# Half of the input matrices of two channel tiles, formed on VectorE instead of GpSimd

## The chip, the cores and the metric

The kernel runs on one core of one Trainium2 chip. The metric is the device time of an execution in microseconds (us). A core has five engines with a queue each: TensorE (PE, its weight loads are listed as PEld), VectorE (DVE), ScalarE (ACT), GpSimd (POOL) and SyncE (SP, which starts the DMAs here). They run their queues in order and meet at semaphores.

## The reference

One layer on 512 tokens of width 1024 in float32: a mixer with three branches, then a mixture of 16 experts. The branches are window attention, a gated linear recurrence (with a convolution ahead of it) and a diagonal state-space layer run forward and backward. What matters here is the third. Each of its 32 groups has 16 channels and 64 complex states per direction:

```
bbar_r = sr[..., None] * b_re - si[..., None] * b_im
bbar_i = sr[..., None] * b_im + si[..., None] * b_re
bu_r = jnp.einsum('blgc,gnc->blgn', u, bbar_r)
bu_i = jnp.einsum('blgc,gnc->blgn', u, bbar_i)
_, _, hr, hi = lax.associative_scan(_complex_combine, (ar, ai, bu_r, bu_i), axis=1, reverse=reverse)
```

The state h follows h[l] = abar * h[l-1] + bu[l], forward and backward, and the output is a product of h with c.

## The kernel before

The sequence of 512 tokens is cut into 64 chunks of 8 (`L`, `NC`). Within a chunk the layer is a set of matrix products; only from chunk to chunk is there a scan. For that the kernel forms input matrices: for each channel tile `ct` (four of 128 channels, 4 pairs of groups each), direction `d` and position in the chunk, the complex product of a power of abar (`pw`) and bbar (`bb`). Each half, that is one direction of one tile, takes six instructions of 128x512 elements: two products into `tmpA` and `tmpB` and their difference (real part), two products and their sum (imaginary part), into `wn`. On GpSimd these are lines 669 to 674, each followed by a wait for itself (`link`).

`wn` holds one tile. TensorE turns it (`turn_input_matrices`, 16 transposes through line 804, four for each of four PSUM tiles that ScalarE empties on line 1320). A tile may be formed only when the one before it has been turned (wait on line 656).

What is in front of the experts follows an order written out by hand, the list `EARLY` (lines 103 to 109). Each engine goes through that list and does its own part of each step:

- ("P", key): TensorE multiplies a slab of 128 columns of `w_in` with the normalised tokens, 24 matmuls (lines 834 to 836). ScalarE empties the PSUM bank and rounds the slab after next into its high half `wh` (line 1228); VectorE forms the low half `wl` of the slab after next (`split_lo`, line 468). SyncE loads the slab two further on when a low half is done (`lo_done`).
- ("W", ct): TensorE turns the input matrices of a tile. ("U", ct), ("X", ct) and ("V", 0) are other turns.
- ("S", ct): TensorE forms the chunk inputs of a tile (line 934), VectorE copies them to `X` (line 1677).
- ("G", ct), ("H", ct): the recurrence of the second branch. ("H", ct) on VectorE is lines 1665 to 1671, with two scans.
- ("A", 0): the first scores and softmax.

The last part of the list reads: q0, V 0, W 2, H 3, q1, S 2, q2, W 3, q3, S 3, A 0. When the last chunk inputs are copied, GpSimd starts the scan over 62 chunks (lines 678 to 695), and after it forms the output matrices (lines 713 to 719), which TensorE needs for line 987. TensorE goes on with attention and the gates' projections meanwhile. The branches, the output projection and the experts follow.

Of the kernel before, what the change touches and what calls it, by code (L numbers as in the profile page):

```python
# [6 lines left out]
T, D = 512, 1024  # L7
P = 128
# [4 lines left out]
CT = BW // P  # L13
# [8 lines left out]
G, C, N = 32, 16, 64  # L22
L = 8
NC = T // L
GP = G // 2
# [57 lines left out]
def key_blocks(nb):  # L83
# [19 lines left out]
EARLY = [("P", ("xr", 0)), ("P", ("xr", 1)), ("P", ("xr", 2)), ("P", ("xr", 3)), ("C", 0), ("P", ("u", 0)),  # L103
# [6 lines left out]

# [83 lines left out]
def hybrid_block(nc, x, norm1_g, w_in, attn_sink, conv_w, conv_b, w_r, b_r, w_i, b_i, lam,  # L194
# [5 lines left out]
    MUL, ADD, SUB, MAX = ALU.mult, ALU.add, ALU.subtract, ALU.max  # L200
    BIG, TP, SC = plan()
# [4 lines left out]
    with ctx:  # L206
# [3 lines left out]
        def sem(name):  # L210
            return ctx.enter_context(nc.semaphore(name))

        def bc(ap, axis, n):

            a = ap.unsqueeze(axis)
            shape = list(a.shape)
            shape[axis] = n
            return a.broadcast_to(shape)
# [75 lines left out]

        wn = mix[:, 1024:3072].rearrange("p (d g m) -> p d g m", d=4, g=4)
        tmpA, tmpB = mix[:, 3072:3584], mix[:, 3584:4096]
        wt = late[:, 0:2048].rearrange("p (b d n) -> p b d n", b=4, d=4)
        sgate = act[:, :].rearrange("p (k t) -> p k t", k=KT)

# [86 lines left out]
        gate_used = sem("gate_used")  # L386
        yg_in = [sem(f"yg_in{t}") for t in range(NT)]
        wn_ready, scan_mul, scan_add = sem("wn_ready"), sem("scan_mul"), sem("scan_add")
        kx_part = sem("kx_part")
        bbd_zero, bbd_ready, cp_ready, kx_ready, mm_in = sem("bbd_zero"), sem("bbd_ready"), sem("cp_ready"), sem("kx_ready"), [sem("mm_in0"), sem("mm_in1")]  # L390
        glu_ready, x_again, x1_sq, x1_root, h2_ready, h2_out = sem("glu_ready"), sem("x_again"), sem("x1_sq"), sem("x1_root"), sem("h2_ready"), sem("h2_out")
        pool_pass, logits_done, eps_ready, x_turned = sem("pool_pass"), sem("logits_done"), sem("eps_ready"), sem("x_turned")
# [99 lines left out]
        def slab_last_job(key):  # L492

            if key[0] == "p":
                return BIG.index(("p", key[1], 2 * key[2] + 1))
            if key[0] == "wo":
                return BIG.index(("wo", NT - 1, key[1]))
            if key[0] == "z":
                return BIG.index(("z0", key[1]))
            return BIG.index(key)  # L500

        block = ctx.enter_context(nc.Block())

# [111 lines left out]
        def _(pool):  # L615
# [37 lines left out]
            for ct in range(CT):  # L653
                if ct:

                    pool.wait_ge(full["tp"], TP.index(("w", ct - 1, 3)) + 1)
                tv = [t.rearrange("p (g j c) -> p g j c", g=4, j=L) for t in (tmpA, tmpB)]
                for d in range(2):
                    cols = slice(d * GP + 4 * ct, d * GP + 4 * ct + 4)

                    def power(r):
                        rows = pw[:, r, L - 1::-1, cols] if d == 0 else pw[:, r, 0:L, cols]
                        return bc(rows.rearrange("p j g -> p g j"), 3, C)

                    def b_of(r):
                        return bc(bb[:, 2 * d + r, 4 * ct:4 * ct + 4, :], 2, L)

                    dst = [wn[:, 2 * d + r].rearrange("p g (j c) -> p g j c", j=L) for r in range(2)]
                    link(nc.gpsimd.tensor_tensor(tv[0], power(0), b_of(0), MUL))
                    link(nc.gpsimd.tensor_tensor(tv[1], power(1), b_of(1), MUL))  # L670
                    link(nc.gpsimd.tensor_tensor(dst[0], tv[0], tv[1], SUB))
                    link(nc.gpsimd.tensor_tensor(tv[0], power(0), b_of(1), MUL))
                    link(nc.gpsimd.tensor_tensor(tv[1], power(1), b_of(0), MUL))
                    nc.gpsimd.tensor_tensor(dst[1], tv[0], tv[1], ADD).then_inc(wn_ready, 1)
                    pool.wait_ge(wn_ready, 2 * ct + d + 1)

            pool.wait_ge(*emptied("sc", ("st", KT - 1)))
            with pool.Fori(1, NC - 1, 2) as s0:
# [121 lines left out]
        def _(pe):  # L800
# [112 lines left out]
                ins.then_inc(full["tp"], 1)  # L913

            def turn_input_matrices(ct):
                pe.wait_ge(wn_ready, 2 * ct + 2)
                for g4 in range(4):
                    bank = pe_bank(pe, "tp", ("w", ct, g4))
                    for q in range(4):
                        ins = turn(bank[:, q * P:(q + 1) * P], wn[:, q, g4, :])  # L920
                    ins.then_inc(full["tp"], 1)
# [560 lines left out]
        def _(dve):  # L1482
# [3 lines left out]
            def link(ins):  # L1486

                steps[0] += 1
                ins.then_inc(dve_step, 1)
                dve.wait_ge(dve_step, steps[0])  # L1490
# [157 lines left out]
            def c_out(_):  # L1648
                for r in range(2):
# [4 lines left out]
                        ins = nc.vector.tensor_copy(cc[rows, r], src)  # L1654
                    emptying("tp", ins)

            def lru_inputs(ct):

                dve.wait_ge(*emptied("big", ("lru", ct, 1, 1)))
                dve.wait_ge(conv_done, CT)  # L1660
                tt(l_i[:, :, :], l_i[:, :, :], bc(xcv[:, ct, :], 1, 2), MUL)
# [18 lines left out]
            def first_softmax(u):  # L1680
# [2 lines left out]
                softmax_max(u)  # L1683
                softmax_scale(u)

            work = {"P": rest_of, "C": c_out, "G": lru_inputs, "H": lru_scans,
                    "S": chunk_inputs_out, "A": first_softmax}
            for step, arg in EARLY:
                if step in work:
# [324 lines left out]
```

## Time and profile before

| | us |
|---|---|
| median of three runs | 819.98 (819.16 to 822.61) |
| the profiled execution | 825.36 |
| its span, as the rows count it | 823.7 |
| TensorE busy | 716.5 (87%) |
| VectorE busy | 409.1 (50%) |
| GpSimd busy | 352.8 (43%) |
| ScalarE busy | 331.3 (40%) |

All rows come from the one profiled execution; their times are us from the start of its span. A timeline row has start, duration, engine, line, operation, output and inputs, shape and count, and in brackets how long the engine was idle before it and what ended that. A row of the waits has who waited for whom, us in total, how many times, and the longest.

### The profile page before, as it was taken

Reading aid. Unit: us, or ns where it says so; the run is one execution under the profiler, and the core shown is the slowest. Engines: PE = TensorE matmul, PEld = TensorE weight load, DVE = VectorE, ACT = ScalarE, POOL = GpSimd, SP = SyncE. Lnnn points to the kernel's source line nnn. Section 1 sums busy time; section 2 is a strip of 40 time slices with the busy share of each in tenths; the row PEclk is TensorE's granted clock in tenths of the full one; section 3 lists DMA queues with packets and bytes.
Section 4 is the critical chain, followed back from the end, with each engine's and each line's share of the span. In section 5 each row is a group of like instructions: output and inputs, shape, how many; then the busy total and the mean of one; then the engine's idle time right before and its main releaser. Section 6 shows DMA issues by size and latency. Waiting matters only on the chain.

```text
span 823.7 us, 10101 instructions
## 1 busy us (share of the span) xinstructions
PE 716.5 (87%) x3458; PEld 483.6 (59%) x3458; DVE 409.1 (50%) x706; ACT 331.3 (40%) x496; POOL 352.8 (43%) x455
## 2 busy tenths in 40 slices
PE   2979899969999999699989999999857999999940
PEld 1866667657565656466767744355455777766620
DVE  3797745273545443362442013311564777766717
ACT  6427667723555541013223300022313566655503
POOL 3482846683777778978840200000051333332100
PEclk9998999988999999899999999999966999999995
DMA  7421121221022033142145382560139699999436
GB/s 232 102 77 50 54 77 42 65 77 49 25 77 59 19 76 77 51 103 77 29 101 128 88 302 70 157 233 26 66 106 310 217 333 338 311 329 343 142 133 261
DMA packets 113824, 111.54 MB, mean 135 GB/s; under 512 B 15707, under 2 KB 101879, under 8 KB 113720
## 3 DMA queue, kind: packets, MB, share of 16 engines
q1 hardware_dynamic: 104384, 99.10, 38.5%
q0 software_dynamic: 6288, 10.31, 3.8%
q10 hardware_dynamic: 3112, 1.61, 0.8%
q8 instruction: 24, 0.39, 0.2%
q14 instruction: 16, 0.13, 0.1%
HBM read 104.49 MB, written 12.66 MB: 142 GB/s over the span
## 4 chain that ended last, share of the span: by engine, by line
PE 58%; POOL 15%; issue 9%; DVE 6%; ACT 5%; DMA 3%; SPq 2%; POOLq 1%; ACTq 1%; DVEq 0%
PE big L824 8%; PE big L1074 7%; PE big L834 6%; PE big L1150 6%; PE big L836 5%; PE big L835 5%; PE tp L804 4%; POOL X L693 3%; PE sc L1127 3%; PE sc L1128 3%; PE sc L1129 3%; POOL X L689 3%; PE big L1009 2%; DMA r<-in_moe_w 2%; PE big L894 2%
## 5 line engine op out<-in xcount | busy, mean ns | idle before, releaser
L834 PE MATMUL big<-hnh,wh 128*128 128x512 f32 x336 | 139.1, 414 | 4.6 <-DVE wl L468 4.6
L835 PE MATMUL big<-hnl,wh 128*128 128x512 f32 x336 | 133.9, 398 | 0.0
L836 PE MATMUL big<-hnh,wl 128*128 128x512 f32 x336 | 133.9, 398 | 0.0
L468 DVE TENSOR_TENSOR wl<-wraw,wh 128x1024 fp32r<-128x1024 f32 x36 | 56.1, 1564 | 59.7 <-ACT wh L1228 58.5
L834 PEld LDWEIGHTS big<-hnh,wh 128*128 128x128 f32 x336 | 65.0, 193 | 27.3 <-issue 8.3
L836 PEld LDWEIGHTS big<-hnh,wl 128*128 128x128 f32 x336 | 64.9, 193 | 14.4
L835 PEld LDWEIGHTS big<-hnl,wh 128*128 128x128 f32 x336 | 65.0, 193 | 13.9 <-issue 1.0
L1150 PE MATMUL big<-r,late 128*128 128x512 f32 x128 | 58.0, 596 | 4.3 <-DMA r<-in_moe_w 2.8
L1074 PE MATMUL big<-wlate,mix 128*128 128x512 f32 x128 | 57.8, 597 | 1.8 <-DVE mix L1707 1.5
L1127 PE MATMUL sc<-w13h,xgTh 128*128 128x512 f32 x128 | 53.8, 421 | 6.0 <-DVE xgTl L1952 3.5
L824 PE MATMUL big<-act,wplain 128*128 128x512 f32 x128 | 57.6, 593 | 0.0
L756 POOL DMA_INDIRECT xrp<-hn_rows,idx x15 | 24.4, 1625 | 73.4 <-PE tp L804 68.2
L1128 PE MATMUL sc<-w13l,xgTh 128*128 128x512 f32 x128 | 52.1, 407 | 0.0
L1129 PE MATMUL sc<-w13h,xgTl 128*128 128x512 f32 x128 | 52.0, 406 | 0.0
L1914 DVE TENSOR_TENSOR w13l<-r,w13h 128x1024 fp32r<-128x1024 f32 x32 | 38.9, 1223 | 18.5 <-ACT w13h L1399 13.0
L1233 ACT ACTIVATE xrp<-big 128x512 f32<-128x512 f32 x21 | 12.5, 597 | 80.3 <-PE big L836 80.2
L1228 ACT ACTIVATE wh<-wraw 128x1024 fp32r<-128x1024 f32 x42 | 44.0, 1050 | 0.0
L765 POOL DMA_INDIRECT pair_rows<-U,idx x16 | 16.1, 1006 | 62.8 <-DVE U L1928 59.7
L1150 PEld LDWEIGHTS big<-r,late 128*128 128x128 f32 x128 | 23.1, 190 | 28.6 <-issue 27.0
L1399 ACT ACTIVATE w13h<-r 128x1024 fp32r<-128x1024 f32 x32 | 33.5, 1056 | 15.8 <-PE sc L1129 15.8
L685 POOL TENSOR_TENSOR late<-aa,X 128x64 f32<-128x64 f32 x62 | 24.1, 389 | 34.9 <-POOL X L693 20.5
L1074 PEld LDWEIGHTS big<-wlate,mix 128*128 128x128 f32 x128 | 23.2, 190 | 26.6 <-issue 23.9
(294 smaller groups left out, 1360.3 us busy)
## 6 DMA issues: line engine op xcount, KB each, us to landing
r<-in_moe_w SPq DMA_DIRECT2D x32, 1024.0 KB, 11.9
wraw<-in_w_in SPq DMA_DIRECT2D x38, 512.0 KB, 4.1
act<-in_moe_w SPq DMA_DIRECT2D x8, 1024.0 KB
h<-in_moe_w SPq DMA_DIRECT2D x8, 1024.0 KB, 11.0
wlate<-in_w_out SPq DMA_DIRECT2D x8, 512.0 KB, 4.1
r<-in_x SPq DMA_DIRECT2D x4, 512.0 KB, 6.3
wraw<-in_w_in SPq DMA_DIRECT2D x8, 256.0 KB, 3.5
wplain<-in_w_branch SPq DMA_DIRECT2D x4, 512.0 KB, 4.3
```

The source lines that it names most:

```text
L468: tensor_tensor(wl[:, m % 2, :], wraw[:, m % WR, :], wh[:, m % 2, :].bitcast(f32), SUB).then_inc(lo_done(m)[0], 1)
L824: ins = mmul(bank[:, :], w[:, k, :], rhs[:, k, :], start=(k == 0), stop=(k == ks - 1))
L834: mmul(bank[:, :], w[0][:, k, :], hnh[:, k, :], start=(k == 0), stop=False)
L835: mmul(bank[:, :], w[0][:, k, :], hnl[:, k, :], start=False, stop=False)
L836: ins = mmul(bank[:, :], w[1][:, k, :], hnh[:, k, :], start=False, stop=(k == KT - 1))
L1074: ins = mmul(bank[:, :], mixed[:, k, t * P:(t + 1) * P], w[:, k % 2, :], start=(k == 0), stop=(k == KT - 1))
L1127: mmul(bank, xgTh[:, h, k, :], w13h[:, :, k], start=(k == 0), stop=False)
L1128: mmul(bank, xgTh[:, h, k, :], w13l[:, :, k], start=False, stop=False)
L1129: ins = mmul(bank, xgTl[:, h, k, :], w13h[:, :, k], start=False, stop=(k == KT - 1))
L1150: ins = mmul(banks["big"][2 * h + q][:, :], hT[:, h, k, :], w[:, k, q * 512:(q + 1) * 512], start=(k == 0), stop=(k == 1))
L1228: fn(wh[:, m % 2, :], wraw[:, m % WR, :], ACT.Copy).then_inc(hi_ready, 1)
L1914: tt(w13l[:, :, KC_K * c:KC_K * (c + 1)], w13[slot][:, :, KC_K * c:KC_K * (c + 1)], w13h[:, :, KC_K * c:KC_K * (c + 1)].bitcast(f32), SUB) ...
```

## The change

For tiles 0 and 1 nothing changes. For tiles 2 and 3 GpSimd forms the forward half only. The six instructions of the backward half go to VectorE as a new step ("D", ct) of the order, which stands behind W 1 for tile 2 and behind W 2 for tile 3; on VectorE that is behind the split that belongs to the step "v" and behind the one that belongs to q0. VectorE waits there, as GpSimd does, until TensorE has turned the tile before. It uses two more buffers, `tmpG` and `tmpH`. TensorE's turns wait for both halves (`wn_ready` and a new semaphore `wn_back`).

```diff
-         ... ("H", 2), ("P", "v"), ("W", 1), ("U", 2), ("X", 3),
-         ("P", ("gr", 3)), ("U", 3), ("S", 1), ("G", 3), ("P", ("q", 0)), ("V", 0), ("W", 2), ("H", 3),
+         ... ("H", 2), ("P", "v"), ("W", 1), ("D", 2), ("U", 2), ("X", 3),
+         ("P", ("gr", 3)), ("U", 3), ("S", 1), ("G", 3), ("P", ("q", 0)), ("V", 0), ("W", 2), ("D", 3), ("H", 3),
...
+        tmpG, tmpH = r1[:, 11264:11776], r1[:, 11776:12288]
...
+        def wn_halves(ct):
+            return 2 * min(ct + 1, CT - 2) + max(ct + 3 - CT, 0)
+
+        def input_factors(d, ct):
+            cols = slice(d * GP + 4 * ct, d * GP + 4 * ct + 4)
+            def power(r):
+                rows = pw[:, r, L - 1::-1, cols] if d == 0 else pw[:, r, 0:L, cols]
+                return bc(rows.rearrange("p j g -> p g j"), 3, C)
+            def b_of(r):
+                return bc(bb[:, 2 * d + r, 4 * ct:4 * ct + 4, :], 2, L)
+            dst = [wn[:, 2 * d + r].rearrange("p g (j c) -> p g j c", j=L) for r in range(2)]
+            return power, b_of, dst
...
-                for d in range(2):
+                for d in range(2 if ct < CT - 2 else 1):
+                    power, b_of, dst = input_factors(d, ct)
...
-                    pool.wait_ge(wn_ready, 2 * ct + d + 1)
+                    pool.wait_ge(wn_ready, wn_halves(ct) - 1 + d if ct < CT - 2 else wn_halves(ct))
...
-                pe.wait_ge(wn_ready, 2 * ct + 2)
+                pe.wait_ge(wn_ready, wn_halves(ct))
+                if ct >= CT - 2:
+                    pe.wait_ge(wn_back, ct + 3 - CT)
...
+            def input_matrices_back(ct):
+                dve.wait_ge(full["tp"], TP.index(("w", ct - 1, 3)) + 1)
+                tv = [t.rearrange("p (g j c) -> p g j c", g=4, j=L) for t in (tmpG, tmpH)]
+                power, b_of, dst = input_factors(1, ct)
+                tt(tv[0], power(0), b_of(0), MUL)
+                link(tt(tv[1], power(1), b_of(1), MUL))
+                link(tt(dst[0], tv[0], tv[1], SUB))
+                tt(tv[0], power(0), b_of(1), MUL)
+                link(tt(tv[1], power(1), b_of(0), MUL))
+                link(tt(dst[1], tv[0], tv[1], ADD))
+                dve.nop().then_inc(wn_back, 1)
```

## Rows read from the trace of the kernel before

**Rows 1.** The page, part 4: the chain that ended last, by engine.
```profile
PE 58%; POOL 15%; issue 9%; DVE 6%; ACT 5%; DMA 3%; SPq 2%; POOLq 1%; ACTq 1%; DVEq 0%
```

**Rows 2.** The waits, 130 to 200 us.
```profile
POOL late L685 <- DVE X L1677: 14.4, 1, 14.4
...
PE tp L804 <- POOL mix L674: 7.6, 1, 7.6
```

**Rows 3.** The timeline of GpSimd, 130 to 200 us.
```profile
162.50 1.11 POOL L669 TENSOR_TENSOR mix<-pw,bb 128x512 f32<-128x512 f32 x1 [5.94 <-PE tp L804]
...
172.51 1.91 POOL L669 TENSOR_TENSOR mix<-pw,bb 128x512 f32<-128x512 f32 x1
174.50 1.43 POOL L670 TENSOR_TENSOR mix<-pw,bb 128x512 f32<-128x512 f32 x1
176.01 1.59 POOL L671 TENSOR_TENSOR mix<-mix 128x512 f32<-128x512 f32 x1
...
180.91 2.12 POOL L674 TENSOR_TENSOR mix<-mix 128x512 f32<-128x512 f32 x1
197.40 0.35 POOL L685 TENSOR_TENSOR late<-aa,X 128x64 f32<-128x64 f32 x1 [14.37 <-DVE X L1677]
```

**Rows 4.** The timeline of TensorE, 130 to 200 us.
```profile
135.12 1.03 PE L804 MATMUL tp<-cst,mix 128*128 128x128 f32 x8
137.40 1.15 PE L804 MATMUL tp<-cst,mix 128*128 128x128 f32 x8 [1.25 <-ACT late L1320]
...
169.78 0.50 PE L834 MATMUL big<-hnh,wh 128*128 128x512 f32 x1
...
183.08 3.83 PE L804 MATMUL tp<-cst,mix 128*128 128x128 f32 x16 [7.57 <-POOL mix L674]
186.56 0.78 PE L834 MATMUL big<-hnh,wh 128*128 128x512 f32 x1
...
192.96 2.09 PE L934 MATMUL sc<-U,late 128*64 128x64 f32 x64
```

**Rows 5.** The waits, 300 to 420 us.
```profile
PE sc L987 <- POOL r L719: 7.4, 2, 7.2
```

**Rows 6.** The timeline of VectorE, 130 to 200 us.
```profile
132.92 1.22 DVE L1665 SCALAR_TENSOR_TENSOR r<-r 128x1024 f32<-128x1024 f32 x1 [1.52 <-ACT r L1294]
...
139.15 2.13 DVE L468 TENSOR_TENSOR wl<-wraw,wh 128x1024 fp32r<-128x1024 f32 x1
147.94 1.68 DVE L468 TENSOR_TENSOR wl<-wraw,wh 128x1024 fp32r<-128x1024 f32 x1 [6.66 <-ACT wh L1228]
...
159.85 1.23 DVE L468 TENSOR_TENSOR wl<-wraw,wh 128x1024 fp32r<-128x1024 f32 x1 [4.44 <-ACT wh L1228]
...
173.55 1.42 DVE L1669 TENSOR_TENSOR r<-r 128x512 f32<-128x512 f32 x1
175.00 1.47 DVE L1671 TENSOR_TENSOR act<-act,r 128x512 f32<-128x512 f32 x1
176.40 2.29 DVE L468 TENSOR_TENSOR wl<-wraw,wh 128x1024 fp32r<-128x1024 f32 x1
```

**Rows 7.** Busy time by stretch: engines in us, then granted clock, DMA share, GB/s.
```profile
130.00:140.00 10.00, 8.46 (x52) 6.73 (x50) 8.31 (x10) 6.91 (x11) 2.54 (x2) 1.00 0.24 52
183.00:187.00 4.00, 3.92 (x17) 3.54 (x18) 0.00 (x0) 1.84 (x4) 0.03 (x1) 0.50 0.86 261
```

**Rows 8.** The timeline of ScalarE, 130 to 200 us.
```profile
193.56 1.05 ACT L1228 ACTIVATE wh<-wraw 128x1024 fp32r<-128x1024 f32 x1
```

**Rows 9.** The slab buffer `wraw`, 150 to 215 us: its loads from issue to landing.
```profile
DMA to landing us min/median/max: 3.3/3.8/4.3
```

**Rows 10.** The timeline of VectorE, 36 to 50 us.
```profile
40.72 0.69 DVE L1576 TENSOR_TENSOR bb<-mix 128x512 f32<-128x512 f32 x1
41.44 2.76 DVE L1574 TENSOR_TENSOR mix<-r,mix 128x512 f32<-128x512 f32 x1
```

**Rows 11.** The timeline of GpSimd, 28 to 62 us.
```profile
41.12 2.54 POOL L468 TENSOR_TENSOR wl<-wraw,wh 128x1024 fp32r<-128x1024 f32 x1 [0.31 <-ACT wh L1228]
```

More of the change, by code:

```diff
@@ L388, in hybrid_block @@
         wn_ready, scan_mul, scan_add = sem("wn_ready"), sem("scan_mul"), sem("scan_add")
-        kx_part = sem("kx_part")
+        kx_part, wn_back = sem("kx_part"), sem("wn_back")
         bbd_zero, bbd_ready, cp_ready, kx_ready, mm_in = sem("bbd_zero"), sem("bbd_ready"), sem("cp_ready"), sem("kx_ready"), [sem("mm_in0"), sem("mm_in1")]
@@ L657, in _ @@
                 tv = [t.rearrange("p (g j c) -> p g j c", g=4, j=L) for t in (tmpA, tmpB)]
-                for d in range(2):
[L659 to L668, printed above, removed]
+                for d in range(2 if ct < CT - 2 else 1):
+                    power, b_of, dst = input_factors(d, ct)
                     link(nc.gpsimd.tensor_tensor(tv[0], power(0), b_of(0), MUL))
@@ L1684, in first_softmax @@
                 softmax_scale(u)
-            work = {"P": rest_of, "C": c_out, "G": lru_inputs, "H": lru_scans,
+            work = {"P": rest_of, "C": c_out, "D": input_matrices_back, "G": lru_inputs, "H": lru_scans,
                     "S": chunk_inputs_out, "A": first_softmax}
```

2 rows, old and new, of the table EARLY are left out of this document.

## The prediction, made before the changed kernel was run

> **What bounds the kernel now.** I read the page's chain of work first: TensorE carries 58% of the span and GpSimd 15% [rows 1]. So TensorE is the resource that is used up, but for a good while somebody else decides when it may go on, and the change is about GpSimd. The next view is the waits of the stretch 130 to 200 us, in which the input matrices of the last two channel tiles are formed. TensorE has one wait there for GpSimd's line 674, the last instruction of a half, and it takes 7.6 us. The other line to see is GpSimd's own: it waits 14.4 us for VectorE's copy on line 1677 before the scan begins [rows 2]. Only one wait for line 674 is counted, so of the two last tiles only one is late. The timelines say which.
>
> On GpSimd [rows 3] tile 3 may start only when tile 2 is turned, at 162.50; its forward half ends and its backward half begins at 172.51, and the last instruction begins at 180.91 and ends at 183.0. On TensorE [rows 4] the turns of tile 3 start at 183.08 after 7.57 us of waiting, so the block of 24 matmuls for slab q2, which is next before them, ends at 175.51. Slab q3 starts at 186.56, the last chunk inputs (line 934) at 192.96. From these VectorE copies, and the scan starts on GpSimd at 197.40 [rows 3].
>
> The gap counts to the end of the kernel only if what follows is tied to it. The scan and then the forming of the output matrices run one after the other on GpSimd, until TensorE's line 987, which waits 7.2 us for line 719 of GpSimd in one instance [rows 5]. So GpSimd's chain, which starts with the scan, still sets the pace some 150 us on, and TensorE's attention work starts from the same q3. Both move together when q3 moves.
>
> **The change, part by part.** The sum is made on the profiled execution (825.36 us, span 823.7), which lies 0.65% above the median of 819.98. I take the difference over unchanged.
>
> (a) Tile 2, GpSimd. Six instructions go. TensorE reaches the turns of tile 2 without a wait for GpSimd today, so this half gains nothing by itself.
>
> (b) Tile 2, VectorE. The step stands behind the split that starts at 139.15 and ends at 141.28; the next split starts at 147.94, after 6.66 us of waiting for ScalarE [rows 6]. Six products and sums of 128x512 go into this hole. GpSimd is forming its forward half then, so each VectorE instruction takes turns with one of GpSimd. No row shows these six on VectorE. The nearest are the two of 128x512 at 173.55 and 175.00, which begin 1.45 and 1.40 us apart from the next, while GpSimd's begin 1.51 us apart (174.50 to 176.01), or 1.67 with the longer 1.59 us of the one that forms the result [rows 3, 6]. I take 4 x 1.51 + 2 x 1.67 = 9.4 us for all six as a pair, and so VectorE is done at about 150.5 or somewhat before. Queued behind the six are the split at 147.94 (slab q1), the copy of tile 1's chunk inputs and a product for the recurrent scans; all are pushed by some 2 to 3 us. q1 is multiplied only after the turns of tile 2, which end just before GpSimd's 162.50, over 10 us behind that split, and the copy frees banks that are wanted after q1. Cost: nothing, as long as the delay stays under those 10 us.
>
> (c) Tile 3, GpSimd. Now the forward half alone, from 162.50, beside VectorE: 9.4 us, so it is done at 171.9. TensorE comes at 175.5. The 7.57 us of waiting is gone with 3.6 us to spare.
>
> (d) Tile 3, VectorE. This is where the new limit is. The step stands behind the split of slab q2 (159.85) and waits for TensorE's turns of tile 2, that is until about 162.4. Queued behind it are the recurrent scans of the last tile (lines 1665 to 1671) and then the split of slab q3, without which TensorE can't start q3. Today the scans and that split end at 178.69 (176.40 + 2.29) [rows 6], hidden behind TensorE's wait. Afterwards: 162.4 + 9.4 = 171.8 for the six; then the scan step with GpSimd idle, 139.15 - 132.92 = 6.23 us as tile 2's took [rows 6]; then the split, in the 1.23 us that the one at 159.85 took beside an idle GpSimd, where it takes 2.29 now. The added wait on TensorE and VectorE's closing semaphore step stand behind 171.8 and ahead of nothing that is due. Sum: 171.8 + 6.2 + 1.2 = 179.2.
>
> (e) TensorE. The turns of tile 3 start at 175.5. Tile 1's turns, which also follow a projection without a gap, took from 135.12 to 138.55 [rows 4] (137.40 + 1.15), 3.4 us, so TensorE would be ready for q3 at 178.9. The split comes at 179.2. q3 starts at 179.2 instead of 186.56: 7.4 us earlier.
>
> (f) The clock. After the 7.57 us of waiting the granted clock in the stretch 183 to 187 is 0.50, the lower level of 1.2 GHz; with the short waits of 130 to 140 it is 1.00 [rows 7]. q3 took 186.56 to 192.96, 6.40 us, where q2 took 169.78 to 175.51, 5.73. Without the wait in front I expect the full clock: another 0.67 us.
>
> Sum: 7.4 + 0.7 = 8.1 us earlier for the last chunk inputs, the copy, the scan and the first scores. 819.98 - 8.1 = 811.9; I say 812.
>
> **What could take it back.** The split of q3 releases the load of the slab after next. That release hardly moves (178.69 to 179.2), while ScalarE's rounding of this slab, at 193.56 today [rows 8], moves to about 185.4. Loads of this buffer land in 3.3 to 4.3 us [rows 9], so by 183.5: 1.9 us to spare. It costs nothing below a landing time of 6.2 us.
>
> **Bounds of the unknown price.** What six VectorE instructions take beside GpSimd is the only term that isn't shown. From below: alone, such an instruction takes 0.69 us (40.72) [rows 10], so 4.1 us; then TensorE's own 178.9 decides, and it is 0.3 us more gain. From above: where VectorE's instructions have twice the columns, GpSimd's begin 1.99 us apart (172.51 to 174.50) [rows 3]. Six pairs of 2.0 are 12.0 us: VectorE is done at 174.4, q3 may start at 181.8, 4.7 us earlier, or 5.4 with the clock. GpSimd would be done at 174.5, still ahead of TensorE. I take 1.51 because those instructions have the same 512 columns on both engines.
>
> The way the two engines get in each other's way shows at 41.44: a VectorE instruction of 128x512 took 2.76 us against 0.69 at 40.72 [rows 10]; on GpSimd one of 128x1024 had begun at 41.12 and ran until 43.66 [rows 11]. The Trainium skill (SBUF — State Buffer, section "Who interferes with whom") says that a VectorE instruction with two inputs in SBUF and a GpSimd instruction that reads SBUF exclude each other, the first one holding the port for the whole instruction. These rows agree with that. Taken to the letter it speaks against this change, and what it would make of the time is the first rival below.
>
> **The rivals.**
> 1. Full turns. Every pair costs both durations in full: 1.11 (the GpSimd instruction at 162.50 [rows 3]) + 0.69 [rows 10] = 1.80 us. Six are 10.8 us; VectorE is done at 173.2, q3 starts at 180.6, 6.0 us earlier, 6.6 with the clock: 813.4. For it: one engine does stand still while the other works. Against it: pairs of this size began 1.45 to 1.51 us apart, so the starts and ends of the instructions overlap. The 2.0 us bound belongs to this case too (814.6 to 815.3).
> 2. The gain is given back by the weights. If the load released at 179.2 lands late, ScalarE's rounding, VectorE's split and behind it the copy of the last chunk inputs wait, and with them the scan. Each us over a landing of 6.2 is a us lost; from 10.2 us on less than 4.1 us of the gain are left: 816 to 820. Against it: the longest landing of this buffer was 4.3 us.
> 3. Slower than before: VectorE becomes the bound. If the six of tile 3 took so long that the split of q3 came after 186.56, the step would cost more than the wait it removes. The point is 186.6 - 7.4 - 162.4 = 16.8 us for the six, 2.8 us each; from there 6 us are lost for each us of an instruction, and at 3.5 us each the kernel stands at 824. For it: an instruction of 2.76 us exists [rows 10]. Against it: it met a GpSimd instruction of twice the columns [rows 11], and here GpSimd has only 512 columns to hold it up.
> 4. The change does nothing: tile 3's turns wait as long as before, now for VectorE. That would need the step to start late. Nothing in front of it in VectorE's queue waits past 161.1, so I give this no chance of its own; what is left of it is in rival 2's figure.
>
> **Chances and range.** Forecast (810 to 813): 0.66. Rival 1 (813 to 816): 0.17. Rival 2 and small give-backs of other kinds (816 to 824): 0.12. Rival 3 (over 824): 0.05. About 0.5%, 4.1 us, is what a measurement of this kernel can tell from no change. Faster by more: forecast, rival 1: 0.83. Within: 0.12. Slower: 0.05. For the range, the upper bound of the unknown price gives 815.3 and about half of the three runs' spread of 3.45 us lies on either side of the forecast: 810 to 816.
>
> **What would show it.** Right: TensorE's wait for line 674 in this stretch is gone; the turns of tile 3 start within 0.5 us of the end of q2, near 175.5; the six VectorE instructions of tile 3 begin about 1.5 us apart from 162.4 on; q3 waits for the split of VectorE, if at all, for under 1 us and runs in about 5.7 us at a granted clock near 1.00; the scan starts near 189.3, and the TensorE wait for line 719 is still there, about as long. Wrong: a new TensorE wait for VectorE of several us in front of q3 (rival 1 or 3), a VectorE split that waits for ScalarE and a weight load at 185 (rival 2), or a scan that starts 8 us earlier in a kernel that ends less than 6 us earlier, which would say that what follows isn't tied to it as I read it.

## The result, and the profile after

| | before | after |
|---|---|---|
| median, us, on the same chip | 820.87 (10 runs, 818.85 to 822.96) | 809.22 (9 runs, 807.06 to 813.40) |
| ratio | | 0.9862 (0.9839 to 0.9885) |
| the profiled execution, us | 825.36 | 813.23 |
| its span, us | 823.7 | 811.6 |

The kernel is 1.4% faster, 11.7 us between the medians; forecast were 8.1. The time of 809.2 lies 0.8 us below the range of 810 to 816. Each ratio, here and below, is formed from fast runs alone and isn't the quotient of the two medians beside it.

Line numbers have moved: TensorE's 804, 834, 934, 987 are now 814, 844, 946, 999; GpSimd's 669 to 674, 685, 719 are 679 to 684, 695, 729; VectorE's 468 and 1677 are 469 and 1702, its recurrent scans 1690 to 1696. The new six are 1674 to 1679.

The chain of work that ended last, by engine, answers to [rows 1]: GpSimd's share has gone from 15% to 10%.

```profile
PE 61%; POOL 10%; issue 9%; DVE 8%; ACT 4%; DMA 3%; SPq 1%; POOLq 1%; ACTq 1%; DVEq 0%
```

The waits of the changed kernel, 130 to 193 us, answer to [rows 2]: who waited for whom, us in total, times, longest.

```profile
POOL mix L679 <- PE tp L814: 21.2, 2, 13.8
POOL late L695 <- DVE X L1702: 17.5, 1, 17.5
...
PE big L844 <- DVE wl L469: 0.6, 1, 0.6
```

TensorE's 7.6 us for the last instruction of a half is gone. What has come is 0.6 us for VectorE's split ahead of q3. GpSimd now waits 17.5 us ahead of the scan where it waited 14.4: it has slack, and the scan still starts earlier.

The timeline of GpSimd in the changed kernel answers to [rows 3]; three rows like those around them are left out.

```profile
162.74 1.56 POOL L679 TENSOR_TENSOR mix<-pw,bb 128x512 f32<-128x512 f32 x1 [13.84 <-PE tp L814]
164.37 1.45 POOL L680 TENSOR_TENSOR mix<-pw,bb 128x512 f32<-128x512 f32 x1
...
170.62 1.62 POOL L684 TENSOR_TENSOR mix<-mix 128x512 f32<-128x512 f32 x1
189.72 0.35 POOL L695 TENSOR_TENSOR late<-aa,X 128x64 f32<-128x64 f32 x1 [17.48 <-DVE X L1702]
```

The timeline of VectorE in the changed kernel answers to [rows 6].

```profile
160.08 1.23 DVE L469 TENSOR_TENSOR wl<-wraw,wh 128x1024 fp32r<-128x1024 f32 x1 [4.79 <-ACT wh L1240]
162.63 0.69 DVE L1674 TENSOR_TENSOR r<-pw,bb 128x512 f32<-128x512 f32 x1 [1.32 <-PE tp L814]
163.24 1.60 DVE L1675 TENSOR_TENSOR r<-pw,bb 128x512 f32<-128x512 f32 x1
164.87 1.49 DVE L1676 TENSOR_TENSOR mix<-r 128x512 f32<-128x512 f32 x1
166.40 1.66 DVE L1677 TENSOR_TENSOR r<-pw,bb 128x512 f32<-128x512 f32 x1
167.98 1.59 DVE L1678 TENSOR_TENSOR r<-pw,bb 128x512 f32<-128x512 f32 x1
169.61 1.49 DVE L1679 TENSOR_TENSOR mix<-r 128x512 f32<-128x512 f32 x1
171.25 2.08 DVE L1690 SCALAR_TENSOR_TENSOR r<-r 128x1024 f32<-128x1024 f32 x1 [0.15 <-DVE mix L1679]
...
178.33 1.22 DVE L469 TENSOR_TENSOR wl<-wraw,wh 128x1024 fp32r<-128x1024 f32 x1
```

The six begin at 162.63 and end at 171.10, 8.5 us. The first one takes 0.69; GpSimd's first, which starts 0.11 us behind it, is the one that takes longer (1.56 instead of 1.11 [rows 3]). After it the starts lie 1.53 to 1.63 apart, in step with GpSimd's 1.51 to 1.69. The first instruction behind them (2.08) still overlaps GpSimd's last one, which ends at 172.24.

The timeline of TensorE in the changed kernel answers to [rows 4], its last row to [rows 5].

```profile
175.59 1.03 PE L814 MATMUL tp<-cst,mix 128*128 128x128 f32 x8
177.87 1.14 PE L814 MATMUL tp<-cst,mix 128*128 128x128 f32 x8 [1.25 <-ACT late L1332]
...
179.60 0.50 PE L844 MATMUL big<-hnh,wh 128*128 128x512 f32 x1 [0.58 <-DVE wl L469]
...
185.28 2.08 PE L946 MATMUL sc<-U,late 128*64 128x64 f32 x64
...
337.01 1.94 PE L999 MATMUL sc<-r,xrp 128*32 128x128 f32 x32 [7.19 <-POOL r L729]
```

Busy time by stretch in the changed kernel: the turns of tile 3, q3, and what follows. Columns: stretch, length, busy us and count of PE, PEld, DVE, ACT, POOL, then the granted clock, DMA share, GB/s. It answers to [rows 7], where the stretch of 183 to 187, at 0.50, holds the turns and the first 0.4 us of q3.

```profile
175.60:179.60 4.00, 2.17 (x17) 1.62 (x15) 3.93 (x6) 3.56 (x6) 0.00 (x0) 1.00 0.00 0
179.60:185.30 5.70, 5.70 (x26) 4.44 (x26) 2.28 (x3) 0.05 (x1) 0.00 (x0) 1.00 0.64 183
```

The same for the whole of q3 in the kernel before, at 0.88:

```profile
186.56:192.96 6.40, 6.40 (x27) 4.96 (x25) 0.00 (x0) 0.73 (x2) 0.00 (x0) 0.88 0.01 5
```

Up to here the forecast holds. The scan starts 7.68 us earlier; the span is 12.1 shorter. So 4.4 us lie behind the scan, where the two kernels have the same instructions. I cut both profiles at five events behind it: the scan starts; the last output matrix is formed; GpSimd issues its first DMA behind the branch; the 64 matmuls that gather the expert tokens start, and end. Busy time by these stretches in the changed kernel:

```profile
189.72:413.23 223.51, 208.88 (x1052) 138.10 (x1052) 104.12 (x236) 80.32 (x141) 177.42 (x304) 0.98 0.24 63
413.23:455.90 42.67, 42.66 (x334) 33.42 (x333) 10.08 (x20) 13.80 (x17) 0.00 (x1) 1.00 0.33 82
455.90:596.52 140.62, 128.55 (x388) 64.86 (x386) 38.39 (x111) 25.52 (x47) 14.41 (x18) 0.97 0.45 147
596.52:606.28 9.76, 9.76 (x64) 9.57 (x64) 6.86 (x15) 0.00 (x0) 4.89 (x6) 0.75 0.23 68
606.28:811.60 205.32, 166.00 (x665) 115.49 (x664) 131.27 (x162) 102.84 (x144) 47.61 (x44) 0.90 0.80 274
```

The same stretches of the kernel before:

```profile
197.40:420.52 223.12, 208.27 (x1045) 137.38 (x1045) 104.27 (x236) 80.36 (x141) 177.31 (x304) 0.97 0.24 63
420.52:464.76 44.24, 44.24 (x341) 34.74 (x340) 10.09 (x20) 13.80 (x17) 0.00 (x1) 1.00 0.32 79
464.76:605.38 140.62, 128.55 (x388) 64.86 (x386) 38.40 (x111) 25.52 (x47) 14.38 (x18) 0.97 0.45 147
605.38:615.62 10.24, 10.24 (x64) 10.05 (x64) 6.85 (x15) 0.00 (x0) 4.88 (x6) 0.71 0.25 76
615.62:823.70 208.08, 167.00 (x664) 115.79 (x664) 131.24 (x162) 102.74 (x144) 47.55 (x44) 0.91 0.79 270
```

The differences are +0.4, -1.6, 0.0, -0.5 and -2.8 us. Is this part of the change, or does it differ from one execution to the next?

### The profile page after: what moved, and what is told of

Read it like the earlier page. It is cut to its first block, busy times and chain, and to the rows that moved or that the text cites. A ratio compares the mean times of both kernels' runs of the same rounds, so it can differ in the third digit from the quotient of the medians.

```text
span 811.6 us, 10103 instructions
## 1 busy us (share of the span) xinstructions
PE 712.0 (88%) x3458; PEld 480.4 (59%) x3458; DVE 419.3 (52%) x718; ACT 331.0 (41%) x496; POOL 334.9 (41%) x443
## 3 DMA queue, kind: packets, MB, share of 16 engines
q10 hardware_dynamic: 3112, 1.61, 0.8%
## 4 chain that ended last, share of the span: by engine, by line
PE 61%; POOL 10%; issue 9%; DVE 8%; ACT 4%; DMA 3%; SPq 1%; POOLq 1%; ACTq 1%; DVEq 0%
PE big L834 9%; PE big L1086 7%; PE big L844 6%; PE big L1162 6%; PE big L846 6%; PE big L845 6%; PE tp L814 4%; POOL X L703 3%; PE sc L1139 3%; PE sc L1141 3%; PE sc L1140 3%; POOL X L699 3%; DMA r<-in_moe_w 2%; PE big L1021 2%; PE big L904 2%
## 5 line engine op out<-in xcount | busy, mean ns | idle before, releaser
L469 DVE TENSOR_TENSOR wl<-wraw,wh 128x1024 fp32r<-128x1024 f32 x36 | 53.8, 1500 | 44.6 <-ACT wh L1240 43.3
L834 PEld LDWEIGHTS big<-act,wplain 128*128 128x128 f32 x128 | 24.1, 189 | 24.6 <-issue 23.4
```

What stands on the lines that cost most here:

```text
L469: tensor_tensor(wl[:, m % 2, :], wraw[:, m % WR, :], wh[:, m % 2, :].bitcast(f32), SUB).then_inc(lo_done(m)[0], 1)
L834: ins = mmul(bank[:, :], w[:, k, :], rhs[:, k, :], start=(k == 0), stop=(k == ks - 1))
```

## The experiments

Two theories stand against each other. By the sum, the wait is worth its own length and 0.7 us of clock at q3, and the rest is scatter between executions. By the clock, short waits of TensorE cost a second time: low-clock stretches, far behind the wait too, go away with it. In the recorded expectations A and L are theories by the sum, F is the one by the clock; P and H are explained where they stand. The first group of runs takes the change apart, the second sets waits and fills them, the third repeats the two kernels. All times in the table are medians in us; "before" is the kernel before on the same chip. Three runs of one execution each stand in the text only.

| run | this | before | ratio (95%) | scan starts | from then to the end of the span |
|---|---|---|---|---|---|
| tile 3's half alone | 811.20 | 822.81 | 0.9863 (0.9836 to 0.9890) | 190.61 | 621.6 |
| tile 2's half alone | 823.10 | 822.81 | 0.9996 (0.9974 to 1.0019) | 197.88 | 624.0 |
| split ahead of the scans | 812.46 | 822.81 | 0.9876 (0.9855 to 0.9896) | 188.43 | 621.5 |
| six twice | 819.32 | 821.64 | 0.9987 (0.9960 to 1.0014) | 194.28 | 621.2 |
| wait filled, in before | 820.23 | 821.64 | 1.0002 (0.9969 to 1.0035) | 194.93 | 622.2 |
| late wait filled, in before | 816.52 | 821.64 | 0.9947 (0.9914 to 0.9981) | 194.54 | 616.9 |
| two waits filled, in after | 815.43 | 819.15 | 0.9953 (0.9925 to 0.9982) | 189.78 | 628.3 |
| before, again | 822.41 | 822.81 | 0.9998 (0.9975 to 1.0021) | 196.65 | 622.3 |
| before, a third time | 821.80 | 821.17 | 1.0018 (0.9978 to 1.0057) | 198.32 | 616.0 |
| after, again | 810.58 | 821.64 | 0.9892 (0.9851 to 0.9932) | 189.13 | 619.8 |
| after, a third time | 811.73 | 821.17 | 0.9895 (0.9859 to 0.9931) | 187.79 | 621.7 |
| after, a fourth time | 807.81 | 821.17 | 0.9865 (0.9821 to 0.9909) | 189.00 | 617.1 |

**One half each.** Tile 3 alone, and tile 2 alone (`BACK = [2]` and D 3 taken out instead):

```diff
+BACK = [3]
-         ... ("P", "v"), ("W", 1), ("D", 2), ("U", 2), ("X", 3),
+         ... ("P", "v"), ("W", 1), ("U", 2), ("X", 3),
-                for d in range(2 if ct < CT - 2 else 1):
+                for d in range(1 if ct in BACK else 2):
```

> Only tile 3's backward half is on VectorE; tile 2 is formed wholly on GpSimd, as before the change. Theory A (tile 2's half is hidden, the wait ahead of tile 3's turns is the whole gain): the scan starts near 189.7 us as with both halves, and the time is that of the whole change, 809 (within 2 us). Rival (tile 2's half on VectorE pays too, by freeing GpSimd or by what it does to the order of the loads, which would be where the 3 us beyond the forecast are from): 811 to 813, the scan still starts near 189.7.

> Only tile 2's backward half is on VectorE; tile 3 is formed wholly on GpSimd. Theory A: TensorE's wait ahead of tile 3's turns is there in full, 7 to 8 us, the scan starts near 197.4 and the time is that of the kernel before, 821 within 1.5 us. Rival (tile 2's half pays by itself): 817 to 819 with the scan at the same 197.4.

The timeline of TensorE with tile 3's half alone, then with tile 2's half alone:

```profile
180.51 0.50 PE L845 MATMUL big<-hnh,wh 128*128 128x512 f32 x1 [0.58 <-DVE wl L470]
```

```profile
183.60 3.83 PE L815 MATMUL tp<-cst,mix 128*128 128x128 f32 x16 [7.56 <-POOL mix L685]
```

Tile 3's half brings the whole gain, tile 2's none: with it alone the old wait stands there as it was. In us, 811.20 lies in the range given for the rival and 823.10 above the one given for theory A, but the kernel before took 822.81 on this chip; the ratios, 0.9863 beside 0.9862 for the whole change and 0.9996, decide.

**The split ahead of the recurrent scans.** This takes the last 0.6 us wait in front of q3 away.

```diff
-         ... ("W", 2), ("D", 3), ("H", 3), ("P", ("q", 1)), ("S", 2), ...
+         ... ("W", 2), ("D", 3), ("P", ("q", 1)), ("H", 3), ("S", 2), ...
```

> The whole change, and the recurrent scans of the last tile (step H 3) stand behind the split of slab q3 instead of ahead of it, on VectorE and on ScalarE. Theory A (behind the change the split of q3 is late by the 0.58 us for which TensorE waits): the wait goes, q3 starts near 179.0 instead of 179.6, the scan at 189.1; 808.6, not to be told from the whole change at 809.2. Rival (the scans, which now end later, hold the copy of the chunk inputs of tile 2 or the product in the attention stage): 811 to 815.

From the start of tile 3's turns to line 946 it took 8.84 us (175.15 to 183.99) instead of 9.69 (175.59 to 185.28), so the place does what it should. The time of 812.46 is not the 808.6 expected and lies in the rival's range; by the ratio (0.9876 beside 0.9862, the intervals overlap) it can't be told from the whole change.

**A wait for VectorE in place of the one for GpSimd.** The six of tile 3 are done twice, the second time for nothing.

```diff
+                for _ in range(1 if ct < CT - 1 else 2):
```

> The whole change, but VectorE forms tile 3's backward half twice, one after the other (the second time without GpSimd beside it): some 4.4 us more ahead of the recurrent scans. Theory L (a us of delay of q3's split is a us at the end): q3 starts near 183.3, the scan near 193.4 or, with one low-clock stretch behind TensorE's wait, 194.0, and the time is 3.7 to 4.4 us over that of the changed kernel, 813 to 814. Theory F adds that the low clock behind the 2.2 us wait before the gates' slab (416 in the kernel before, 408 in the changed one) may or may not return, by where it falls, worth 1.6 us: 813 to 816. Rival (what follows isn't tied to the scan): 809 to 811.

The timeline of TensorE in this run, and busy time of q3's stretch:

```profile
181.94 0.80 PE L844 MATMUL big<-hnh,wh 128*128 128x512 f32 x1 [4.82 <-DVE wl L469]
```

```profile
181.94:189.84 7.90, 7.90 (x25) 6.10 (x25) 2.28 (x3) 0.00 (x0) 0.00 (x0) 0.69 0.66 199
```

Two rows of VectorE's timeline show the same line beside a busy GpSimd and with GpSimd idle:

```profile
161.34 1.61 DVE L1676 TENSOR_TENSOR r<-pw,bb 128x512 f32<-128x512 f32 x1
...
170.83 0.68 DVE L1676 TENSOR_TENSOR r<-pw,bb 128x512 f32<-128x512 f32 x1
```

The wait grows from 0.58 to 4.82, by 4.2 us, and q3 takes 7.90 us where it took 5.68, 2.2 more, at a granted clock of 0.69: 6.4 us at one place. At the scan 4.6 of them are to be seen (194.28 against 189.72), as this execution had come to the step 1.9 us earlier (160.73 against 162.63). The median is higher by some 9 us than that of the changed kernel on the same chip (819.32 against 810.58), so both ranges (813 to 814, 813 to 816) were missed; where the 2.3 us beyond the 6.4 arise is not shown. The sum had no such price: here a wait ahead of 5.7 us of matmuls costs its length and 2.2 us of clock. With three more VectorE instructions in place of six, once, it looks the same on a smaller scale.

```diff
+                if ct == CT - 1:
+                    for _ in range(3):
+                        link(tt(tv[0], power(0), b_of(1), MUL))
```

> The changed kernel with three more products of 128x512 on VectorE behind tile 3's half: q3's split is 2.2 us later, TensorE waits 2.8 us ahead of q3 instead of 0.6. Theory L (a us at the split is a us at the end): scan at 191.9, 811.5 to 812.5. Theory F (a wait of TensorE also costs clock): q3 takes 6.2 to 7.9 us instead of 5.7, the scan starts at 192.4 to 194.1, 813 to 815. The low clock near 410 stays away as in the changed kernel.

The timeline of TensorE and two stretches of busy time in this run:

```profile
183.12 0.80 PE L844 MATMUL big<-hnh,wh 128*128 128x512 f32 x1 [2.89 <-DVE wl L469]
```

```profile
183.12:190.33 7.21, 7.21 (x24) 5.55 (x24) 2.27 (x3) 0.00 (x0) 0.00 (x0) 0.77 0.73 217
...
411.20:415.20 4.00, 4.00 (x11) 3.16 (x12) 2.11 (x1) 0.00 (x0) 3.83 (x3) 0.57 0.74 196
```

2.3 us more of waiting and 1.5 us more of q3 (7.21 against 5.68), as theory F had it. The second stretch, at 0.57, lies behind a wait for VectorE's split that is taken up below; the low clock near 410, which was to stay away, is there. The scan starts at 194.77 and the one execution took 818.44, both above what either theory gave, with 819.15 for the kernel before: one execution can't say more.

**A longer wait in the kernel before.** The fifth instruction of tile 3's backward half on GpSimd three times, and six times.

```diff
+                    for _ in range(3 if (ct, d) == (CT - 1, 1) else 1):
```

> The kernel before, with one instruction of tile 3's backward half on GpSimd (line 673) done three times: TensorE's wait ahead of the turns grows by 2.4 us, the scan starts near 199.8. Theory P (whether the low clock near 416 occurs depends on when that stretch comes): with scans started between 188.4 and 194.9 it did not occur in seven profiles, with 196.6 to 197.9 it did in three; here it may vanish again, and the 44.2 us from the end of the output matrices to the last turn of the state-space branch are 42.7. Rival H (it hangs on the low clock that TensorE's long wait ahead of tile 3's turns leaves, as in the kernel before): 44.2 stay.

> As the last, with the instruction done six times: the wait grows by 6 us, the scan starts near 203.4. Theory P: either of 42.7 and 44.2, by where it falls. Rival H: 44.2. For both, a us more of waiting is at least a us at the end: 826 to 829.

The waits are 9.92 and 13.46 us instead of 7.57, as expected. The scans start at 195.69 (199.8 expected; q2 ended 3.1 us earlier in this execution than in [rows 4]) and 203.20 (203.4). The stretch of 44.2 us takes 42.6 in both, so rival H falls: a longer wait in front of tile 3's turns, and no low clock near 416. The single executions took 815.59 and 822.83, and 826 to 829 was expected of the second. The kernel before scattered from 813.36 to 823.62 on that chip, so neither says what a us of this wait is worth.

**Filling waits.** If the clock is the point, matmuls without use in a wait must bring something. First 28 of them in the kernel before, ahead of the turns of tile 3; then 8 in the kernel before, ahead of a wait for VectorE at 413 us; then 30 and 7 in the changed kernel.

```diff
+                if ct == CT - 1:
+                    bank = pe_bank(pe, "tp", ("w", ct, 0))
+                    for i in range(28):
+                        mmul(bank[:, :], hnh[:, i % KT, 0:P], hnh[:, i % KT, :], start=True, stop=True)
```

> The kernel before, with 28 matmuls of 128x512 on TensorE inside its wait ahead of tile 3's turns, into a bank that the turns overwrite: work added, nothing moved, GpSimd forms both halves. Theory F (the low clock behind the wait is the price of standing idle): the granted clock from 183 to 193 is 1.00, q3 takes 5.7 us instead of 6.4 and the scan starts 0.7 us earlier, 196.7 beside 197.4; the time is 0.7 us less, or 2.3 less if the low clock at 416 does not occur either. Rival (no clock to win; the matmuls only add): equal or up to 1 us slower.

> The kernel before, with 8 matmuls of 128x512 on TensorE ahead of the wait for the gates' slab at 413 (2.2 us, VectorE's split), into a bank that the slab's own matmuls overwrite. Theory F: no low clock from 416 to 420, and the 44.2 us from the end of the output matrices to the last turn of the state-space branch become 42.6; 1.6 us less than the kernel before. Rival (the low clock comes from something else than this wait): 44.2 stay, time equal.

> The changed kernel with TensorE kept busy in two waits that are left: 7 matmuls of 128x512 ahead of the first scores (a wait of 1.6 us) and 30 ahead of the first lag kernels (a wait of 7.2 us for GpSimd), into banks that are overwritten. Work added, nothing moved. Theory F: the low-clock stretches behind these waits (192 to 196 and 334 to 342 in the changed kernel) go, 1.6 and up to 2.5 us: 805 to 808 where the changed kernel has 809 to 811, ratio 0.982 to 0.986. Rival (the waits end when they end and the clock gives nothing back): 0.986 to 0.990.

The timeline of TensorE with 28 matmuls in the wait, and busy time of the turns and q3:

```profile
182.53 1.09 PE L804 MATMUL tp<-cst,mix 128*128 128x128 f32 x8 [1.26 <-POOL mix L674]
```

```profile
182.50:190.50 8.00, 7.66 (x42) 6.10 (x42) 0.00 (x0) 2.17 (x4) 0.00 (x0) 1.00 0.43 131
```

Turns and q3 take 7.96 us (182.53 to 190.49) where they took 9.88 [rows 4]: filling the wait is worth 1.9 us at this place and not q3's 0.7 alone, because the turns run faster as well (2.3 us against 3.5). In the time 1.9 us is inside the interval of 0.33% to either side, so the ratio of 1.0002 neither shows nor excludes it. Besides, the time less the span is 2.9 us in this run's median where it is 1.7 in the kernel before; why, no run shows. With 8 matmuls at 413 the time fell by 0.5% (0.9914 to 0.9981), more than the 1.6 us expected, but the stretch that they were to shorten is 42.6 us long in several kernels without them, so this doesn't tell the theories apart. In the changed kernel 37 matmuls made it slower: 0.9953 where the change alone stands between 0.9862 and 0.9895, outside what either theory gave, though in its profile the stretch of 191 to 195 is at 1.00 as theory F had it. So filling a wait holds the clock at its place; whether it shortens the kernel stays open, with one of three runs faster, one level and one slower than without.

**Both kernels again.** Five runs repeat them unchanged, to see how much of the 4.4 us belongs to one execution.

> The kernel before, unchanged, for a second profile of the same program. If the 3 us beyond the forecast lie in what changes from one execution to the next (the granted clock behind short waits, the weights of the experts), this profile differs from the first by 1 to 4 us in the stretches behind the scan start, and agrees with it within 0.5 us up to there. If they are tied to the change, both profiles of this kernel agree everywhere within 0.5 us, the 17.0 us of the stretch from 407 to 424 and the 26.0 us of the stretch from 734 to 760 among it. Ratio 1.000.

> The changed kernel once more, for a second profile. Theory F (beyond the 7.4 us of the earlier start, the gain is low-clock stretches of TensorE that do not occur any more): up to the scan's start at 189.7 and behind the last output matrix (from 413 to 456) this profile is as the first, with no low clock near 408 to 416, and it differs from the first only by the number of low-clock stretches elsewhere, some 1.7 us each, and by up to 4 us in the experts. Rival (the clock at 408 to 416 is chance): the 42.7 us from the end of the output matrices to the last turn of the state-space branch come out at 44.2 here. Time 809 to 811.

> The changed kernel, third profile. If the 3 us come with the execution: from the scan's start (189 to 191) to the end of the output matrices 223.1 to 223.5 us as in all profiles; the 42.6 or 44.2 from there to the last turn of the state-space branch by whether the clock falls near 410; the experts anywhere from 201 to 209. Ratio 0.985 to 0.992. If they come with the change: 42.6, a gather of 9.7 us, and 203.6 to 205.3 for the experts again.

> The changed kernel, fourth profile: as the third. An execution of a mean clock near 0.958 is looked for, to see which low-clock stretches it lacks; each is worth up to 1.7 us, so 808 us at 0.958 beside 812 at 0.951.

> The kernel before, third profile. If the excess comes with the execution: the scan at 196.6 to 197.9 or up to 3 us earlier where low-clock stretches ahead of it are lacking; 42.6 or 44.2 from the end of the output matrices to the last turn; ratio 1.000. If it comes with the change: 44.2 again and a gather of 10.2 us.

The table above has their times. The last stretch of the kernel before, a third time, and of the changed kernel, a fourth time, as busy time:

```profile
614.18:814.30 200.12, 162.03 (x664) 112.81 (x664) 131.25 (x162) 102.78 (x144) 47.53 (x44) 0.93 0.83 281
```

```profile
605.09:806.10 201.01, 162.19 (x664) 112.78 (x664) 131.29 (x162) 102.67 (x144) 47.52 (x44) 0.93 0.82 280
```

The experts take 200.1 to 208.1 us in three profiles of the kernel before and 201.0 to 205.3 in four of the changed one. The same 664 matmuls are busy 162.0 us at a clock of 0.93 or 167.0 at 0.91. So most of the 2.8 us was a difference between two executions. In the two profiles that were compared first, the 1.6 us of the second stretch come from a fall of the clock behind one wait of TensorE for VectorE's split. It lies ahead of the cut, which GpSimd sets, so TensorE comes to the cut with 7 matmuls more to do (341 against 334). The timeline of TensorE and busy time behind it, in the kernel before:

```profile
415.40 0.50 PE L834 MATMUL big<-hnh,wh 128*128 128x512 f32 x1 [2.17 <-DVE wl L468]
```

```profile
415.40:419.40 4.00, 4.00 (x12) 3.19 (x13) 2.11 (x1) 0.00 (x0) 3.83 (x3) 0.67 0.76 196
```

The same two views of the changed kernel:

```profile
408.09 0.50 PE L844 MATMUL big<-hnh,wh 128*128 128x512 f32 x1 [2.21 <-DVE wl L469]
```

```profile
408.09:412.09 4.00, 4.00 (x17) 3.30 (x18) 2.12 (x1) 0.00 (x0) 3.83 (x3) 1.00 0.74 191
```

And busy time behind the same wait in the run with six times the fifth instruction, where q3 came latest of all:

```profile
421.18:425.18 4.00, 4.00 (x18) 3.31 (x19) 2.11 (x1) 0.00 (x0) 3.83 (x3) 1.00 0.76 198
```

The wait is the same 2.2 us and the matmuls are the same; once the clock falls and once it doesn't. It fell in two of three profiles of the kernel before and in none of four of the changed one. With tile 2's half alone it is there, but so it is in two variants without the old wait: with three more instructions, and with filled waits, whose scan is at 189.78 where the changed kernel without it has its own at 189.72. The runs with waits of 9.92 and 13.46 us don't have it. Neither the old wait nor the place of the scan decides it.

The means of the profiles, four of the changed kernel against three of the kernel before, by stretch: to the scan 188.91 against 197.46, -8.55; to the last output matrix +0.3; the 44 us stretch -1.1; the gather -0.2; the experts -0.4. Together 10 us. The first of these is not all from the change, as the executions reach the place at different times. From the end of q2 to the scan the kernel before takes 21.9, 21.7 and 21.9 us, the changed one 14.1 in all four profiles: 7.7 us less. The other 0.85 us lie ahead of the end of q2. That scatters without any change: the kernel with 8 matmuls at 413, which is the kernel before up to there, has its scan at 194.54. With whole spans of 814.3 to 823.7 and 806.1 to 811.6 us, seven profiles can't place a us or two.

All executions on record give the same total: 34 of the changed kernel have a mean of 810.5 (806.0 to 817.7), 125 of the kernel before 820.9 (812.3 to 826.2), 10.4 us. On the two chips where repeats of the changed kernel ran beside the kernel before it is 9.7 us (25 and 63 executions), 2.0 beyond the 7.7 at the place.

For each of these executions the mean granted clock is on record as well, 0.954 in the mean of the 25 and 0.946 in that of the 63. The profiles have only the levels 0.50 and 1.00, so that is 74.2 us at the lower level and 87.8, or 13.6 less with the change. In the three profiles of the kernel before, 10.2, 6.8 and 10.2 us of it lie at the wait that the change removes and just behind. This is the stretch in the first of them; a clock of 0.71 over 17.5 us is 10.2 us at 0.50:

```profile
175.50:193.00 17.50, 9.94 (x43) 8.10 (x42) 6.41 (x5) 3.93 (x6) 7.22 (x5) 0.71 0.30 90
```

The changed kernel has none there. That leaves some 4.5 us of low clock (give or take 3.5) that it lacks elsewhere. Within either kernel, an execution with a us more at the lower level took about 0.4 us longer (0.36 and 0.42, by a straight line through each kernel's executions). As an estimate from these numbers, the low clock elsewhere is worth 1.6 to 1.9 us, as rough as the 4.5, and about what lies beyond the place. This is a relation over many executions; it doesn't show where those stretches lie, nor that the change is their cause.

## Why the prediction was right and where it was wrong

The direction, the place and the mechanism at the place were right; the step that carried the gain from this place to the whole kernel failed, and the range was too narrow at its lower end. By its steps:

- (a), (b): tile 2 gains and costs nothing (0.9996). The split behind its six moved from 147.94 to 150.32, 2.4 us, inside the 2 to 3 given, and nobody waited for it.
- (c): GpSimd's forward half done at 172.24 (171.9 forecast), ahead of TensorE's 175.59.
- (d): the six took 8.5 us (9.4 forecast). Pairs began about 1.5 to 1.6 us apart, as taken, but the sum counted six whole pairs, and VectorE's last instruction ends 1.1 us ahead of GpSimd's. Behind them 0.85 us was given back, since the first scan instruction still met GpSimd (2.08 against 1.22 [rows 6]), where the sum had GpSimd idle. The split ended at 179.55 (179.2): the two errors cancel, which is luck.
- (e): the turns began without a wait; q3 at 179.60 (179.2), with a wait of 0.58 (under 1).
- (f): q3 took 5.68 us at a clock of 1.00 (5.73). The turns gained nothing from the clock, as (e) had it: they follow q2 at once and wait for ScalarE (1.25 us), and take 3.4 us as tile 1's. The kernel before lost 0.72 us in the first matmuls of its q3, which stood at 0.88 as a whole.
- Scan at 189.72 (189.3). TensorE's wait for the output matrices stands at 7.19 (7.2), as argued.
- The upper bound's row (172.51 to 174.50 [rows 3]) was misread: VectorE ran its scan of 128x512 (line 1668) and a product of 128x512 beside it, not twice the columns. GpSimd's two instructions beside VectorE's 128x1024, at 166.25 and 168.30, begin 2.05 us apart from the next, so the bound of 2.0 hardly moves.
- Rival 1, full turns of 1.80 us a pair: in tile 3 the starts lie 1.53 to 1.63 apart, in tile 2 1.41 to 1.80. The Trainium skill (SBUF — State Buffer, "Who interferes with whom") says that a VectorE instruction with two SBUF inputs and a GpSimd instruction that reads SBUF exclude one another. The trace agrees that they hold each other up (1.61 us beside GpSimd, 0.68 alone, the same line); the sum of both durations is not what a pair of tile 3 cost.
- Rival 2: ScalarE rounds the slab at 185.88 (about 185.4 forecast), right behind its emptying of q3's bank, so the weights were in time. The longest landing in this stretch was 5.0 us, under the 6.2 given. Rival 3: the split was done at 179.55, 7 us ahead of the point (186.56) from which it would have cost time. Rival 4: no wait of the old length is left.

The step that failed is the one that set the frame: "I take the difference over unchanged" [the opening of the change part by part], with its term (f), 0.67 us at q3, as the only price of the clock. The sum was made at one place and carried to the end of the kernel as if all ahead of it and behind it were fixed. At its place the sum holds: 7.7 us from the end of q2 to the scan (8.1 forecast). The two medians differ by 11.7 us, all executions by 10.4 in the mean, and those on the two chips with repeats by 9.7: 2.0 to 4.0 us more. What the runs show in that step's place: every execution has its own number of stretches at the low clock elsewhere, such as the one at 415 us (1.6 us) and those that make the experts take 208.1 us or 200.1, and over many executions the changed kernel has less of that time, by an estimate 1.6 to 1.9 us worth. Why isn't settled: the fall at 415 us is missing from one profile of the kernel before and is there in two variants without the old wait, and the experts' times of the two kernels overlap.

The second error is the base and the lower end of the range. The three runs (819.16 to 822.61) were taken for the scatter of the kernel; single executions of either kernel lie 12 to 14 us apart. Half of 3.45 us below the forecast gave 810. The median of nine runs is 809.2, those of the repeats are 807.8 to 811.7, and the mean of all 34 executions, 810.5, lies just inside the range. The base of 819.98 was 0.9 us below the 820.87 of ten runs; from the latter the forecast would have been 812.8, further off, so here the error of the base helped.

## What to carry to other kernels

Look for the engine whose queue has a hole at the time at which another one is late, and check what stands behind the moved step: here that gave every point in time up to the scan within 0.7 us, in part by errors that cancel. Price a TensorE wait as its length plus the clock of the matmuls behind it: in the one execution profiled 4.2 us more of waiting cost 6.4 us at its place. And take the lower end of a range from the scatter of many executions, not from three: where the clock comes and goes by itself, a sum that is right at its place can be off by 2 to 4 us at the end.

## What was unexpected of the hardware

- The same 2.2 us wait of TensorE, ahead of the same matmuls, is followed by a granted clock of 0.67 in one execution and of 1.00 in another; the difference at that place is 1.6 us.
- Matmuls put into a wait hold the clock at 1.00 (turns and q3 7.96 us instead of 9.88), and yet this gave 1.0002 in the kernel before, and in the changed one such matmuls gave a worse ratio than none. One other filled wait gave 0.9947, which the stretch behind it doesn't explain.
- A VectorE instruction of 128x512 beside GpSimd's stream of the same size takes 1.5 to 1.8 us, and the two engines fall into step, one pair each 1.5 to 1.6 us in tile 3 (1.4 to 1.8 in tile 2), where the shortest of GpSimd took 1.11 [rows 3] and VectorE alone 0.69 [rows 10].
